# Order of the last weight blocks, the query blocks and the sample's queries ahead of the first gathers of layer 0

### What does this kernel compute?

```python
def trunk(x, ...):
    for l in range(2):
        h = rmsnorm(x, norm_mix[l])
        out = mixer_ab(h, ...) if l == 0 else mixer_c(h, ...)   # layer 0: gated DeltaNet + RG-LRU
        x = x + out                                             # out ends with  ... @ w_out
        x = x + peer(rmsnorm(x, norm_ffn[l]), w_query[l], sub_keys[l], u[l], v[l])
    return rmsnorm(x, norm_final), ...

def peer(h, w_query, sub_keys, u_emb, v_emb):
    qry = (h @ w_query).reshape(T, 8, 2, 128)
    sc = einsum('thpd,pnd->thpn', qry, sub_keys)        # 2 x 128 keys, 8 heads
    ...top 16 of each half, top 16 of the 256 sums: idx, gate (softmax)
    act = gelu(einsum('thed,td->the', u_emb[idx], h))   # rows of a 16384-row table
    return einsum('the,thed->td', gate * act, v_emb[idx])

# in mixer_ab, per chunk and head: (I + A)^-1 of a strictly lower triangular A, 64 rows (prompt), 32 rows (sample)
```

### What does the change do?

It changes the order of work and the place of buffers in part 0 of layer 0:

- In the ring, the four query blocks (now 11 to 14) stand ahead of the five late blocks of tile 1's projection. The late blocks and their `fill` and `ev_b` move behind tile 0's queries (steps from 21 on), the convolutions that need them too (`cv1`).
- The last four blocks of the output projection have idle buffers of their own (`OW`) and are loaded together, earlier; the query blocks 1 to 7 and 10 are loaded into the arena in smaller pieces as its buffers come free in the stages of the inverse.
- TensorE does all of the sample's output projection at once; its residual comes ahead of tile 0's gate on VectorE. The sample's second query turn, `sample_turn(1)` and then tile 0's transposes follow directly on tile 0's output projection.
- The first gather waits for `mix_d` instead of `out_t`; steps 16 to 19 wait for the query blocks that free their slots.
- For the sample (32 rows) the inverse leaves out the stages `x2`, `m2`, `x3`, `m3`, which only join blocks of over 32 rows.
- A few buffers move (`VNm`, `V0.ON`, the squares' output `OSQ`, `SQ`), and steps are planned otherwise.

```diff
-Q_RING = (10, 11, 12, 13)
-STREAM = IN_A + IN_B[:-LATE_B] + [B_OUT0 + j for j in OUT_A[:4]] + IN_B[-LATE_B:] \
-    + [B_OUT0 + 8 + j for j in Q_RING] + list(range(B_OUT0, B_QKV)) + 2 * list(range(B_QKV, NBLK))
+Q_RING = (11, 12, 13, 14)
+STREAM = IN_A + IN_B[:-LATE_B] + [B_OUT0 + j for j in OUT_A[:4]] + [B_OUT0 + 8 + j for j in Q_RING] \
+    + IN_B[-LATE_B:] + list(range(B_OUT0, B_QKV)) + 2 * list(range(B_QKV, NBLK))
...
-    put(0, 4, (("q", 16, 1.2),))
-    put(0, 11, (("cv", 5, 1),))
+    put(0, 1, (("q", 16, 1.15),))
+    put(0, 12, (("cv", 1, 0),))
+    put(0, 21, (("late", 5, 1.3),))
+    put(0, 23, (("cv1", 5, 1.3),))
...
-        OW = [ARf[:, o:o + D] for o in (8192, 9792, 9792 + D, 9792 + 2 * D)]
+        OW = [ARf[:, uv_end:uv_end + D], ARf[:, tm_at:tm_at + D]] \
+            + [v.rearrange("p a b -> p (a b)") for v in (V1.QK, V1.RN)]
...
# SyncE
-            eng.wait_ge(S("kv_tr"), 2)
-            eng.wait_ge(S("qe0"), 1)
-            d(OW[0], T["w"][B_OUT0 + OUT_A[4]]).then_inc(S("ow"), 16)
-            stream(38, S_OUT[0] + 2)
-            eng.wait_ge(S("inv_mm"), 2 * INV.index("x3") + 2)
-            queries(1, 3, ARf[:, D:4 * D], "qw0")
-            stream(S_OUT[0] + 2, S_OUT[0] + 4)
+            for n in (4, 5, 6, 7):
+                d(OW[n - 4], T["w"][B_OUT0 + OUT_A[n]]).then_inc(S("ow"), 16)
+            stream(38, 40)
+            eng.wait_ge(S("inv_mm"), inv_done("n4"))
+            eng.wait_ge(S("bmT"), 2)
+            queries(1, 2, ARf[:, 0:2 * D], "qw0")
+            stream(40, 41)
+            eng.wait_ge(S("inv_mm"), inv_done("x1"))
+            queries(3, 1, ARf[:, 2 * D:3 * D], "qw0")
+            stream(41, S_OUT[0] + 2)
+            eng.wait_ge(S("inv_mm"), inv_done("x3"))
+            eng.wait_ge(S("lru_u0"), 1)
+            queries(4, 3, ARf[:, 3 * D:6 * D], "qw0")
+            stream(S_OUT[0] + 2, S_OUT[0] + 3)
+            eng.wait_ge(S("inv_mm"), inv_done("m3"))
+            queries(7, 1, ARf[:, 6 * D:7 * D], "qw0")
+            stream(S_OUT[0] + 3, S_OUT[0] + 4)
             eng.wait_ge(S("vn_mm"), 2)
             d(QM, T["w"][B_OUT0 + 8].rearrange("p (k f) -> p k f", f=128)).then_inc(S("qw0"), 16)
-            eng.wait_ge(S("s_mm"), 2)
-            for n in (5, 6, 7):
-                d(OW[n - 4], T["w"][B_OUT0 + OUT_A[n]]).then_inc(S("ow"), 16)
-            eng.wait_ge(S("o_ss0"), 5)
-            eng.wait_ge(S("hs"), 1)
-            queries(4, 4, ARf[:, 4 * D:8 * D], "qw0")
-            queries(14, 1, QN, "qw1")
+            queries(10, 1, ARf[:, 7 * D:8 * D], "qw1")
...
# GpSimd, gathers
                 if m == 0:
-                    eng.wait_ge(S("out_t"), 1)
+                    eng.wait_ge(S("mix_d"), 2)
...
-                    eng.wait_ge(S("blk"), S_Q[0] + 2 * (m - FIRST) + 2)
+                    eng.wait_ge(S("blk"), S_Q[0] + (3, 5, 7, 11)[m - FIRST])
...
# ScalarE
-            for r in range(3):
-                hrep(0, r)
             sample_sums(0)
             sample_turned(0)
             sample_scored(0)
-            hrep(0, 3)
-            for k in range(2):
-                silu4(k)
+            eng.wait_ge(S("out_o"), 2)
+            for r in range(4):
+                hrep(0, r)
+            gate_exp(0)
             root_table()
-            ev_b(LATE_B)
             norm(2, only=0)
-            gate_exp(0)
             sample_sums(2)
-            run.upto(1)
             sample_sums(3)
+            sample_turned(1)
             evac_hT(2, only=0)
-            run.upto(2)
-            sample_turned(1)
             sample_scored(1)
...
             queries(0, pace(0))
+            for k in range(2):
+                silu4(k)
+            for j in range(LATE_B):
+                pace(0)("late", j)
+                ev_b(1)
...
# VectorE
                     o_norm(1, 0)
+                    eng.wait_ge(S("out_s"), 1)
+                    residual(0, only=2)
                     o_gate(1, 0)
...
+            pace(0)("cv")
+            conv1(10, 1)
             for k in range(5):
-                pace(0)("cv", k)
-                conv1(10 + k, 1)
-            conv1(15, 1)
+                pace(0)("cv1", k)
+                conv1(11 + k, 1)
...
# all engines, stages of the inverse (WIDE is the index of "x2")
-                    for i, bt in enumerate(bts):
+                    for i, bt in enumerate(bts if st < WIDE else bts[0:1]):
...
# TensorE
             for n in range(4):
                 landed(S_OUT[0] + n)
                 out_s(n)
-            eng.wait_ge(S("s1"), 1)
-            eng.wait_ge(S("sfin"), 1)
-            out_ring(0)
-            on_turn(0, 1, 0)
             eng.wait_ge(S("ow"), 16 * 4)
             eng.wait_ge(S("mix_d"), 1)
             for n in range(4, 7):
                 out_s(n)
             out_s(7).then_inc(S("out_s"), 1)
+            on_turn(0, 1, 0)
             spread(2)
-            out_ring(1)
-            out_ring(2)
+            eng.wait_ge(S("s1"), 1)
+            eng.wait_ge(S("sfin"), 1)
+            out_ring(0)
+            out_t(1, 0)
             transposes(2, only=2)
-            out_t(3, 0)
+            out_t(1, 1).then_inc(S("blk"), 1)
             eng.wait_ge(S("hT_a"), NORM_AT[2] + 1)
             eng.wait_ge(S("hT_v"), NORM_AT[2] + 1)
             sample_q(0)
-            out_t(3, 1).then_inc(S("blk"), 1)
+            eng.wait_ge(S("mix_d"), 2)
+            out_t(5, 0)
             sample_turn(0)
-            eng.wait_ge(S("mix_d"), 2)
+            out_t(5, 1).then_inc(S("out_o"), 1)
+            sample_score(0)
             out_t(4, 0)
-            sample_score(0)
-            out_t(4, 1)
-            for n in (5, 6):
-                for half in range(2):
-                    out_t(n, half)
+            out_t(4, 1).then_inc(S("out_o"), 1)
+            out_ring(2)
+            out_ring(3)
+            out_t(6, 0)
+            out_t(6, 1)
             out_t(7, 0)
             out_t(7, 1).then_inc(S("out_t"), 1)
-            fill(LATE_B)
             sample_q(1)
+            sample_turn(1)
             transposes(2, only=0)
-            sample_turn(1)
             sample_score(1)
             hT_ready(2)
-            eng.wait_ge(S("ev0b"), 24)
...
             queries(0, pace(0))
+            for j in range(LATE_B):
+                pace(0)("late", j)
+                fill(1)
```

More of the change, by code:

```diff
@@ L24 @@
 OUT_A = (4, 5, 6, 7, 0, 1, 2, 3)
-Q_RING = (10, 11, 12, 13)
-STREAM = IN_A + IN_B[:-LATE_B] + [B_OUT0 + j for j in OUT_A[:4]] + IN_B[-LATE_B:] \
-    + [B_OUT0 + 8 + j for j in Q_RING] + list(range(B_OUT0, B_QKV)) + 2 * list(range(B_QKV, NBLK))
-S_IN_B = [24 + j for j in range(24 - LATE_B)] + [52 - LATE_B + j for j in range(LATE_B)]
-S_OUT, S_Q, S_QKV = (48 - LATE_B, 56, 104, 152), (52, 64, 112, 160), (None, None, 80, 128)
-Q_ORDER = ((0, 1, 2, 3, 4, 5, 6, 7), (9, 8, 15, 14, 10, 11, 12, 13))
+Q_RING = (11, 12, 13, 14)
+STREAM = IN_A + IN_B[:-LATE_B] + [B_OUT0 + j for j in OUT_A[:4]] + [B_OUT0 + 8 + j for j in Q_RING] \
+    + IN_B[-LATE_B:] + list(range(B_OUT0, B_QKV)) + 2 * list(range(B_QKV, NBLK))
+S_IN_B = [24 + j for j in range(24 - LATE_B)] + [56 - LATE_B + j for j in range(LATE_B)]
+S_OUT, S_Q, S_QKV = (48 - LATE_B, 56, 104, 152), (52 - LATE_B, 64, 112, 160), (None, None, 80, 128)
+Q_ORDER = ((0, 1, 2, 3, 4, 5, 6, 7), (9, 8, 15, 10, 12, 13, 14, 11))
 def used(i):
-    return i + 1 + (0 if i < S_Q[0] else Q_RING[0] if i < S_OUT[1] else 16 - len(Q_RING))
+    return i + 1 + (0 if i < S_Q[0] else Q_RING[0] if i < S_Q[0] + len(Q_RING) else 16 - len(Q_RING))
 C_CW, C_CB, C_AL, C_DT, C_LM, C_GA, C_GX, C_AN, C_CN, C_H0, NCOL = 0, 64, 68, 77, 86, 90, 94, 98, 99, 100, 104
@@ L236, in build @@
         QT = a(4, 160)
+        tm_at = a.at
         tm = a(2, NKEY)
@@ L312, in build @@
         V0.L1, V0.L2, V0.L3, V0.L4 = (b(4, 163) for _ in range(4))
-        VNm = V0.TS[:, 0:4, :]
+        VNm = V0.KU[:, 0:4, :]
+        OSQ = (V0.BV, V1.TD)
         for M in (V0, V1):
@@ L316, in build @@
             M.VN, M.ON = M.Dm, M.Am
+        V0.ON = V0.KBE
         PART = (V0, V1)
@@ L330, in blkw @@
             return W[:, s, 128 * k:128 * k + 128]
-        OW = [ARf[:, o:o + D] for o in (8192, 9792, 9792 + D, 9792 + 2 * D)]
+        OW = [ARf[:, uv_end:uv_end + D], ARf[:, tm_at:tm_at + D]] \
+            + [v.rearrange("p a b -> p (a b)") for v in (V1.QK, V1.RN)]
         QH = ARf[:, uv_end + D:uv_end + 4 * D]
-        QN = Hf[:, D:2 * D]
         QM = mixT[:, :, 160:288]
@@ L345, in blkq @@
                 return QM[:, k, :]
-            v = QN if j == 14 else ARf[:, D * j:D * j + D] if j < 8 else \
+            v = ARf[:, D * j - D:D * j] if j < 8 else ARf[:, 7 * D:8 * D] if j == 10 else \
                 QH[:, D * (9, 8, 15).index(j):D * (9, 8, 15).index(j) + D]
@@ L352, in wide @@
             return v.rearrange("p (j k f) -> p j k f", k=KT, f=128)[:, :, k, :]
-        SQ = ARf[:, 0:D]
+        SQ = Hf[:, D:2 * D]
         SQT = QT.rearrange("p a b -> p (a b)")[:, 0:256].rearrange("p (a b) -> p a b", b=32)
```

(47 more changed lines are left out.)

### What did one profiled run look like?

How to read it: one execution, slowest core, us unless ns; L and a number is a source line. 1 busy time by engine, 2 the same in 40 slices (tenths; PEclk the granted TensorE clock), 3 DMA queues, 4 the chain that set the end, 5 groups by cost and what they waited for, 6 DMA issues and landing times.

```text
span 1866.0 us, 24898 instructions
## 1 busy us (share of the span) xinstructions
PE 1193.6 (64%) x9100; PEld 719.2 (39%) x9100; DVE 1230.5 (66%) x3080; ACT 738.8 (40%) x2012; POOL 710.4 (38%) x651
## 2 busy tenths in 40 slices
PE   8999675566666658865877566656666744444443
PEld 7995462343244336632355144534235400000000
DVE  5556378888665584587674665568765667677664
ACT  2433245634333343384333342257343334333322
POOL 2020244444433333343333433334443354544442
PEclk9999895687878659966789578777767855555555
DMA  5746699999999999999899999999999999999996
GB/s 195 246 156 222 269 391 415 408 379 421 419 419 418 420 392 416 417 420 419 346 418 417 413 419 418 418 422 368 418 419 419 406 420 421 421 421 421 421 421 283
DMA packets 115481, 717.10 MB, mean 384 GB/s; under 512 B 13239, under 2 KB 14391, under 8 KB 41118
## 3 DMA queue, kind: packets, MB, share of 16 engines
q0 software_dynamic: 82944, 604.02, 78.7%
q1 hardware_dynamic: 31406, 110.20, 15.7%
q10 hardware_dynamic: 1008, 1.29, 0.2%
HBM read 711.34 MB, written 4.12 MB: 383 GB/s over the span
## 4 chain that ended last, share of the span: by engine, by line
DMA 50%; PE 25%; DVE 15%; ACT 5%; issue 3%; POOL 1%; SPq 0%; ACTq 0%; POOLq 0%; DVEq 0%
DMA sb_AR<-in_uv,sb_idx 48%; PE PS L1671 8%; DVE sb_AR L1195 7%; PE PS L2026 5%; DMA sb_W<-in_w 2%; PE PS L1834 2%; POOL sb_AR L625 1%; PE PS L1737 1%; ACT sb_DG L700 1%; PE PS L1657 1%; DVE sb_X L1187 1%; ACT sb_gl L697 1%; PE PS L1924 1%; ACT L697 1%; PE PS L2198 1%
## 5 line engine op out<-in xcount | busy, mean ns | idle before, releaser
L625 POOL DMA_INDIRECT sb_AR<-in_uv,sb_idx x576 | 679.1, 1179 | 1006.4 <-PE PS L2026 915.0
L1195 DVE CUSTOM_DVE_ANT_0 sb_AR<-sb_AR 128x1024 f32<-128x1024 f32 x576 | 703.8, 1222 | 468.1 <-DMA sb_AR<-in_uv,sb_idx 466.8
L2026 PE MATMUL PS<-sb_AR,sb_DG 128*32 128x256 f32 x4608 | 483.4, 518 | 530.5 <-ACT sb_DG L700 509.4
L697 ACT ACTIVATE sb_gl<-sb_dots 128x1 f32<-128x1 f32 x576 | 116.2, 202 | 880.1 <-DVE sb_dots L1195 878.9
L2026 PEld LDWEIGHTS PS<-sb_AR,sb_DG 128*32 128x32 f32 x4608 | 118.1, 127 | 833.5 <-ACT sb_DG L700 727.6
L1671 PE MATMUL PS<-sb_hT,sb_W 128*128 128x128 f32 (+1 forms) x2048 | 316.3, 317 | 5.9 <-DMA sb_W<-in_w 5.4
L1671 PEld LDWEIGHTS PS<-sb_hT,sb_W 128*128 128x128 f32 x2048 | 296.1, 216 | 45.8 <-issue 24.9
L700 ACT ACTIVATE sb_DG<-sb_GR,sb_gl 128x32 f32<-128x32 f32 x576 | 185.0, 321 | 18.7
L697 ACT ACT_TABLE_LOAD x69 | 88.5, 1283 | 1.1
L677 ACT ACTIVATE sb_AR<-sb_Hn 32x1024 f32<-32x1024 f32 x72 | 75.8, 1053 | 1.5
L1117 DVE FIND_INDEX8 sb_AR<-sb_AR 128x8 uint32<-128x128 f32 (+1 forms) x216 | 69.3, 328 | 0.0
(11 more groups left out here) (396 smaller groups left out, 1341.7 us busy)
## 6 DMA issues: line engine op xcount, KB each, us to landing
sb_W<-in_w SPq DMA_DIRECT2D x176, 512.0 KB, 8.0
sb_AR<-in_uv,sb_idx POOLq DMA_INDIRECT x576, 16.6
sb_AR<-in_w SPq DMA_DIRECT2D x7, 512.0 KB, 5.2
sb_AR<-in_w SPq DMA_DIRECT2D x1, 2048.0 KB, 11.6
sb_mixT<-in_kc SPq DMA_DIRECT2D x2, 1024.0 KB, 9.3
sb_hT<-in_vc SPq DMA_DIRECT2D x2, 1024.0 KB, 18.0
sb_AR<-in_w SPq DMA_DIRECT2D x1, 1536.0 KB, 8.3
out_o_k<-sb_AR SPq DMA_DIRECT2D x1, 1152.0 KB, 10.5
```

The lines of the kernel that those rows point to most:

```text
L625: g.indirect_dma_start(UV[:, sl, :], None, T[f"uv{layer}"], bass.IndirectOffsetOnAxis(ap=idx[:, c:c + 1], axis=0)).then_inc(S(f"uv_in{sl}" ...
L697: ch.link(s.activation(gl[:, sl:sl + 1], dots[:, sl:sl + 1], ACT.Gelu_apprx_tanh))
L1195: v.tensor_tensor_reduce(UV[:, sl, 0:D], UV[:, sl, 0:D], Hrep[:, u % 2, :], 1.0, 0.0, ALU.mult, ALU.add, dots[:, k:k + 1]).then_inc(S("dot ...
L2026: r = mm(PS[32 * q:32 * q + 32, 6 + u % 2, 0:256], DG[:, dg, :], UV[:, sl, o:o + 256], start=(c == 0), stop=(c == 31), skip_group_check=True)
```

### What were the times without the change?

| | |
|---|---|
| time, median of 3 | 1866.28 us (1865.41 to 1866.43) |
| the profiled execution | 1866.43 us, span 1866.0 us |
| busy in the span | TensorE 1193.6 us, VectorE 1230.5 us, ScalarE 738.8 us, GpSimd 710.4 us |
| gathers (`in_uv`) | 576, 604.02 MB of 717.10 MB moved |
| one weight block | 512.0 KB, median 8.0 us from issue to landing |
| the chain that ended last | DMA 50%, PE 25%, DVE 15%, ACT 5%; of it the gathers 48% |
| DMA flow by 40 slices of the span | slices 1 to 5: 195, 246, 156, 222, 269 GB/s; from slice 6 on mostly 415 to 422 GB/s |

### What did the forecast say?

Transfers were taken as the limit from about 250 us to the end. Gather 15 coming 19 us earlier, less some 6 us for late blocks, left about 13 to 14 us: 1852 us, range 1841 to 1862 us.

### Did it help?

The kernel needs nearly the same time, 0.33% less.

The changed kernel takes 1860.59 us (median of 20 runs, 1855.09 to 1866.68), the kernel before 1867.44 us (median of 20). The ratio is 0.9967, 95% interval 0.9955 to 0.9978: 6 us faster, between 4 and 8. The profiled execution has a span of 1858.8 us, against 1866.0 us before.

The account below looks back on a forecast made before the run.

Parts of the forecast that it names:

- the idle transfer time that it removes ahead of 250 us: Before about 250 us: with bytes unchanged, the change is worth the idle DMA time removed there, about 13 to 14 us.
- The 2.64 us wait: Sample's chain in part 0: TensorE's wait for output weights, 2.64 us, was to disappear.
- foretold near 179 us: First gather's issue, before at 186.37 us: estimated some 7 us earlier by the order of the pieces.
- The way to end slower that the prediction named first: Earlier query loads hold up tile 1's weight blocks in SyncE's order while crowded VectorE starves gathers: 1872 us; slower, chance 0.08.
- the fifth gather near 192 us: Gather 4, counted from 0, before at 215.81 us: issued some 24 us earlier, tile 0's queries starting near 190 us.
- the sixteenth near 228 us: Gather 15, counted from 0: issued 19 us earlier than before, after 5 us added for the new plan.
- 5 us for the new plan: Gather 4 to gather 15, 31 us before: 5 us added because the plan starts with fewer steps summed.
- 6 us for the late blocks: By gather 15, five late blocks of 512 KB remain to be loaded: some 6 us at 420 GB/s.
- the prediction's sum: Gather 15 19 us earlier, less some 6 us for the late blocks, leaves about 13 to 14 us.
- the limit from about 250 us to the end: From about 250 us on: transfers limit, bytes stay the same, so only idle DMA time removed earlier counts.
- a little may be lost there: From 300 to 350 us, VectorE 45.47 of 50 us busy, late convolutions pushed towards it: a small loss, no size given.

### Why the prediction had the way right and the size wrong

**In short.** The changed kernel is 6 us faster (4 to 8) because a hole in the transfers between its fourth and fifth gather is closed and the first gather comes earlier. Some 14 us were forecast: the gain up to 260 us was put some 5 us too high, and nothing was taken off for part 1 of layer 0 (tile 1's mixer), where nearly 5 us were lost again. Some 4.5 us came back later, for a reason that stays open. The lead spoken of below is the bytes moved up to a point, less those of the kernel before, divided by the full flow of 420 GB/s; each is read from one execution.

**What made the kernel faster.** The prediction said that the change is worth the idle transfer time that it removes ahead of 250 us. Up to there this held. The kernel before waited between its fourth and fifth gather, from 190.40 to 215.81 us, because TensorE first worked off five weight blocks and then waited 10.71 us for query blocks behind them; now the fifth gather comes at 194.37 us. With these blocks put back ahead of the query blocks it came at 213.28 us again, though the first gather stayed as early as with the change. That kernel took 1880.26 us, but it kept the late convolutions, so the lead at 260 us says more: -1.8 us instead of 8.7 us. The earlier first gather is needed too: held back from 180.86 to 188.75 us, which is 2.4 us later than in the kernel before, it takes the fifth gather 7.0 us along, the lead at 260 us is 2.5 us, and the ratio to the kernel before goes from 0.9967 to 0.9992 (0.9975 to 1.0009).

**The wait for output weights and the first gather.** The 2.64 us wait did vanish. The first gather was foretold near 179 us, 7 us earlier; it came at 180.86 us, 5.5 us earlier. Besides the wait, the 32 matmuls behind it took 1.91 us instead of 3.52 us. TensorE reached the sample's output projection only 0.4 us earlier (151.04 and 151.44 us), so the stages left out of the inverse gave little of it. The way to end slower that the prediction named first, earlier query loads holding up tile 1's weight blocks, was not seen: from 90 to 340 us TensorE waited once for a block of the ring, 0.8 us.

**The pace of the first sixteen gathers.** The prediction had the fifth gather near 192 us (194.37; 1.9 us of these 2.4 us were missing at the first gather already) and the sixteenth near 228 us (232.21), 19 us earlier than before; it was 14.5 us. It had charged 5 us for the new plan, which starts with fewer steps summed, and 6 us for the late blocks that are still to be loaded. Between the two gathers 6.9 us were lost. With the plan of the kernel before and all the rest of the change that stretch took 33.03 us instead of 37.84 us (30.95 us in the kernel before): the plan's price is 4.8 us, as charged, and another 2 us are lost with either plan. With the old plan the lead at 260 us was 14.0 us, with the new plan it is 8.7 us. That the 14.0 us equal the prediction's sum is chance, as the sum had the plan's 5 us already taken off. So the gain up to 260 us was put some 5 us too high, and 4.2 us of that show at the sixteenth gather.

**The loss in part 1, the step that failed.** The prediction took the transfers for the limit from about 250 us to the end, so that a lead won before would be kept; "a little may be lost there" was said of the stretch from 300 us on, because VectorE was nearly full, and the sum had nothing for it. The lead fell from 8.7 us at 300 us to 3.9 us at 420 us. At the start of part 1 the transfers don't set the pace: in seven traces with leads from -1.6 to 16.3 us at 300 us, that of the kernel before among them, the ten gathers from number 38 to number 48 (counted from 0) take 28.2 to 28.4 us. At 1.05 MB each that is 372 GB/s, below the full flow of 420 GB/s. The sums that free the gather slots stand among part 1's matmuls in TensorE's order: while TensorE waited 9.1 us for one of these, no sum was done, and gather 35 waited 9.9 us for the next. So the lead behind these stages goes by how much earlier part 1 starts. Gather 34 was 16.8 us earlier than in the kernel before, but gather 35, the first behind that start, 6.6 us.

Two waits of TensorE make the loss. One is these 9.1 us at the start of part 1, for squares that stand behind the late convolutions; those convolutions, put off alone in the kernel before, bring a wait of 7.4 us there, turn 4.0 us of earliness at gather 34 into 3.1 us of lateness at gather 35, and make it slower (ratio 1.0052, 1.0025 to 1.0079). The prediction had suspected VectorE and these convolutions rightly, but not the place and the way: VectorE was fuller from 262 to 286 us, ahead of the squares (21.29 instead of 17.67 us of 24 us), and less busy from 300 to 350 us (42.39 instead of 45.47 us of 50 us). The other wait grew by 2 us, at the gates, for a silu and a table load that were moved there; with them moved back the gathers' step is 7.13 us again instead of 9.07 us. ScalarE's table load of 1.28 us at that place agrees with the Trainium skill, "ScalarE: Activation LUTs", § What ACT_TABLE_LOAD costs, which measured about 1283 ns for one. How much of the 5 us each of the two causes is worth in the changed kernel is shown only roughly: with the silu moved back, and the wait for the squares as long as ever (9.0 us), 1.9 us of lead were lost instead of 4.8 us, in one execution each; the convolutions can't be put back there without the blocks that feed them.

**The bound.** The full flow is 420 GB/s here, from 260 us on. The Trainium skill, "Perfetto Trace Analysis", § Roofline, puts the 16 DMA engines of one core at about 435 GB/s in all; the trace is 3% under that, so for the same bytes there is little to win behind 260 us but the holes.

**The end.** Of the 8.7 us at 260 us 3.9 us were left at 420 us, and the measured gain is 6 us (4 to 8). The trace has another 4.5 us of lead from 1270 to 1310 us, in the attention of layer 1, where the kernel before drops to 316 to 388 GB/s in four windows and the changed kernel stays at 392 to 424. All the altered kernels gain 2 to 5 us there against that one trace, also the kernel before with nothing but its convolutions put off. What does that, a shift of the gathers against the attention or this one execution of the kernel before, stays open: no run separates the two.

The time, 1860.59 us, lies within the range of 1841 to 1862 us, near its slow end; the gain was about 6 us where some 14 were forecast. By the lead of 3.9 us at 420 us alone it would have been some 1863.5 us (an estimate, 1867.44 less 3.9), so it lies in the range only with the 4.5 us that are not explained.

### What carries over to other kernels?

Where a stream of transfers sets the end, keep account of the lead in bytes at each stage: it shows at once what was won, and in which later stage it was lost again, which busy shares don't. An engine that works in order and frees the stream's buffers must not wait for anything else, so work that is put off to let the stream start earlier has to be followed to whatever waits for it. Behind a stage that the engines pace and not the transfers, a lead is worth only as much as that stage starts earlier. And a start that needs two things, here the first gathered rows and the next tile's rows, is only as early as the later of them.

### What did the runs show of the hardware?

Executions that did the same work in the same order were several microseconds apart ahead of the first gather, and the order of these differences is that of the granted clock of TensorE. From 20 to 40 us, where TensorE is busy throughout in both, the changed kernel's trace has a granted clock of 0.83, a mix of the two levels of 1.2 and 2.4 GHz, and that of the kernel with the silu put back has 1.00, all at 2.4 GHz:

```profile
20.00:40.00 20.00, 20.00 (x192) 19.95 (x191) 10.43 (x38) 4.39 (x15) 1.42 (x3) 0.83 0.43 136
```

```profile
20.00:40.00 20.00, 20.00 (x215) 19.96 (x215) 13.69 (x46) 5.58 (x21) 2.35 (x5) 1.00 0.55 179
```

192 against 215 matmuls in 20 us; that run issued its first gather 4.0 us earlier, with no change to the code ahead of it. The kernel before with its convolutions put off lies between: granted clock 0.91 from 20 to 40 us, 202 matmuls, and the first gather 2.6 us earlier than in the kernel before, whose clock was 0.83 there. The first query block of tile 0 took 3.76 us in the changed kernel and 2.02 us with the silu put back (granted clock 0.83 and 1.00 from 180 to 200 us). So a gain of 2 or 3 us, in the leads too, can't be read from one execution, and a place in it must be compared from gather to gather.
